# Moving the loads and sums of a sixth modulation vector from an MLP half to the attention stage of an eight-core float32 kernel

**Profile.** The page is one execution under the profiler, slowest core; times in us unless marked ns, Lnnn a source line. Parts: engine busy times, 40 slices in busy tenths (PEclk is TensorE's granted clock), DMA queues, the critical chain, the costliest instruction groups (busy, mean ns, idle before and its releaser), DMA issues.

```text
span 584.4 us, 9049 instructions; the slowest of 8 cores (576.8 to 584.4 us)
## 1 busy us (share of the span) xinstructions
PE 523.9 (90%) x3401; PEld 396.9 (68%) x3401; DVE 395.6 (68%) x743; ACT 287.6 (49%) x672; POOL 102.3 (18%) x115
## 2 busy tenths in 40 slices
PE   4999999999997999999999999999999777776764
PEld 4776667566766988999999899988678652221221
DVE  3888887577896657997897887878251586434333
ACT  4748343382464548999996454445452122111112
POOL 1000000210320211443340010012200052233300
PEclk9999999999998999999999999999999966555555
DMA  8969755367220597999999899993883569999993
GB/s 234 276 219 299 227 169 171 119 191 230 85 73 0 150 320 232 306 308 306 273 298 317 282 319 301 302 322 128 228 288 92 200 192 324 330 336 335 336 331 125
DMA packets 33627, 139.87 MB, mean 239 GB/s; under 512 B 3877, under 2 KB 4144, under 8 KB 29296
## 3 DMA queue, kind: packets, MB, share of 16 engines
q1 hardware_dynamic: 27648, 100.68, 54.9%
q0 software_dynamic: 5648, 38.26, 20.2%
q10 hardware_dynamic: 288, 0.36, 0.3%
HBM read 139.15 MB, written 0.13 MB: 238 GB/s over the span
## 4 chain that ended last, share of the span: by engine, by line
PE 64%; DMA 16%; DVE 13%; ACT 4%; issue 3%; SPq 0%; ACTq 0%; DVEq 0%
PE psum L555 17%; DMA experts<-in_experts,expert_i 14%; PE psum L554 8%; PE psum L511 6%; PE psum L513 6%; PE psum L512 6%; PE psum L656 3%; DMA ring<-in_tiles 2%; PE psum L636 2%; DVE w_lo L1541 2%; PE psum L826 1%; PE psum L1125 1%; PE psum L621 1%; PE psum L1017 1%; PE psum L1008 1%
## 5 line engine op out<-in xcount | busy, mean ns | idle before, releaser
L555 PE MATMUL psum<-ff,w_hi 128*128 128x448 f32 x256 | 81.0, 374 | 0.2 <-DVE w_lo L1541 0.2
L555 PE MATMUL psum<-h,w_hi 128*128 128x448 f32 x256 | 79.9, 375 | 0.0
L511 PE MATMUL psum<-h,w_hi 128*128 128x256 f32 (+1 forms) x256 | 77.0, 301 | 1.1 <-DVE w_lo L1541 0.8
L1541 DVE TENSOR_TENSOR w_lo<-ring,w_hi 128x512 fp32r<-128x512 f32 x98 | 65.9, 713 | 16.9 <-ACT w_hi L1156 16.5
L2048 DVE CUSTOM_DVE_ANT_0 experts<-experts,psum 128x1024 f32<-128x1024 f32 x32 | 39.0, 1221 | 54.8 <-DMA experts<-in_experts,expert_i 52.0
L512 PE MATMUL psum<-h,w_hi 128*128 128x256 f32 (+1 forms) x256 | 72.0, 281 | 0.0
L513 PE MATMUL psum<-h,w_lo 128*128 128x256 f32 (+1 forms) x256 | 71.9, 281 | 0.0
L554 PE MATMUL psum<-ff,w_lo 128*128 128x224 f32 x248 | 66.6, 268 | 0.2 <-DVE w_lo L1541 0.2
L1156 ACT CAST w_hi<-ring 128x512 fp32r<-128x512 f32 x100 | 57.7, 618 | 14.6 <-PE psum L513 8.6
L554 PE MATMUL psum<-h,w_lo 128*128 128x224 f32 x224 | 60.2, 269 | 0.1
L1541 DVE TENSOR_TENSOR w_lo<-ahead,w_hi 128x512 fp32r<-128x512 f32 x72 | 48.1, 705 | 16.1 <-ACT w_hi L1156 14.7
(11 more groups left out here) (368 smaller groups left out, 996.5 us busy)
## 6 DMA issues: line engine op xcount, KB each, us to landing
ring<-in_tiles SPq DMA_DIRECT2D x71, 512.0 KB, 7.1
ahead<-in_tiles SPq DMA_DIRECT2D x68, 512.0 KB, 7.3
more_ring<-in_tiles SPq DMA_DIRECT2D x49, 512.0 KB, 7.0
const<-in_const POOLq DMA_DIRECT2D x1, 1504.0 KB, 9.4
mixT<-in_x SPq DMA_DIRECT2D x2, 512.0 KB, 8.8
const<-in_const POOLq DMA_DIRECT2D x2, 512.0 KB, 7.9
xT<-in_x_kept SPq DMA_DIRECT2D x1, 896.0 KB, 8.2
ks<-in_filt_w POOLq DMA_DIRECT2D x1, 512.0 KB, 7.0
```

Source lines behind the costliest of these rows:

```text
L511: mm(out, weight[0], moving[0], start=start, stop=False, skip_group_check=skip)
L555: step = mm(banks[bank][:, 0:2 * KEPT], w[0], both, start=begin, stop=last and c == DC - 1)
L1541: tt(w_lo[:, turn(j) % 2, half(n)], tile_of(j)[:, half(n)], w_hi[:, turn(j) % 2, half(n)], ALU.subtract).then_inc(rest_by_vector, 1)
```

**Starting point.**

| what | before |
|---|---|
| median of 3 runs | 582.36 us |
| the profiled execution, its own time | 585.7 us |
| its slowest core, first to last instruction (span) | 584.4 us, core 3 |
| spans of the 8 cores | 576.8 to 584.4 us |
| busy: TensorE, VectorE, ScalarE, GpSimd | 90%, 68%, 49%, 18% of the span |
| read from device memory | 139.15 MB a core, 238 GB/s over the span |

**Task.**

```python
mod = einsum('bd,de->be', silu(c), w_ada) + b_ada
sh1, sc1, g1, sh2, sc2, g2 = split(mod, 6)
h = rmsnorm(x, norm1_g) * (1 + sc1) + sh1
q, k, v, u = split(h @ w_in, 4)
x = x + g1 * (concat([dilated_attention(q, k, v), multiscale_pool(u)]) @ w_out)
h2 = rmsnorm(x, norm2_g) * (1 + sc2) + sh2
x = x + g2 * peer_ffn(h2)
return rmsnorm(x, final_g)
```

**Patch.** The sixth vector is moved as a whole, and its tables with it:

```diff
-ADA_AFTER += [("mlp_out", n) for n in (1, 2, 6, 7, 9, 10, 12, 13, 15, 16, 20, 21, 23, 24, 26, 27, 29, 30)]
-SUM_AFTER = [("mix", 19), ("out", 5), ("mlp_in", 18), ("mlp_out", 4), ("mlp_out", 18), ("pool_in", 0)]
+ADA_AFTER += [("mlp_out", n) for n in (1, 2, 6, 8, 10, 12, 14, 16, 18, 20)]
+ADA_AFTER += [("kq", n) for n in (1, 2, 3, 4, 5, 6)] + [("value2", n) for n in (0, 1)]
+SUM_AFTER = [("mix", 19), ("out", 5), ("mlp_in", 18), ("mlp_out", 4), ("mlp_out", 22), ("out2", 7)]
```

TensorE (the sum leaves `pool_in` and stands behind `out2`; the warm-up matmuls there go from bank 7, which the sum now uses, to bank 5, and one group of 7 becomes 3):

```diff
         whole_tokens(PLACE["pool_in", 0], 0, 2, P)
-        sum_ada(N_MOD - 1)
...
-        nc.tensor.wait_ge(mod_copied, N_MOD)
         tokens_tile(PLACE["value2", 0], 0, 6, KEPT_BLOCK)
...
             step.then_inc(tile_used, 2)
-        keep_busy(7, 7)
+        sum_ada(N_MOD - 1)
+        keep_busy(5, 3)
         row_norm(0)
-        keep_busy(7, 7)
+        keep_busy(5, 7)
         nc.tensor.wait_ge(x_rows_ready, 2)
...
-        keep_busy(7, 3)
+        keep_busy(5, 3)
```

ScalarE (the copy of the sum):

```diff
         round_tile(PLACE["value2", 0])
-        copy_mods("pool_in", 0)
         nc.scalar.wait_ge(att_peak, 1)
...
         root_rows(0)
+        copy_mods("out2", 7)
         load_table(ACT.Exp)
```

VectorE (the adds in the `kq` and `value2` loops; the bias row of g2 leaves the place ahead of the row norm and stands behind the copy of `h2T`; the last stage waits for it):

```diff
         for n in range(DC):
             if 0 < n < HC - 1:
                 rest_tile(PLACE["kq", n + 1])
+            for a in ada_after("kq", n):
+                add_ada(a)
...
-        rest_tile(base + 1)
-        rest_tile(base + 2)
+        for n in range(2):
+            rest_tile(PLACE["value2", n + 1])
+            for a in ada_after("value2", n):
+                add_ada(a)
...
-        nc.vector.wait_ge(mod_copied, N_MOD)
-        add_mod_row(gain2_row, 3, row_consts[:, 1, :]).then_inc(gain_ready, 1)
+        nc.vector.wait_ge(mod_copied, N_MOD - 1)
...
-        nc.vector.wait_ge(gain_ready, 2)
+        nc.vector.wait_ge(gain_ready, 1)
...
+        nc.vector.wait_ge(mod_copied, N_MOD)
+        add_mod_row(gain2_row, 3, row_consts[:, 1, :]).then_inc(gain_ready, 1)
...
         nc.vector.wait_ge(expert_used, STAGES * FETCHES)
+        nc.vector.wait_ge(gain_ready, 2)
```

More of the change, by code:

```diff
@@ L104 @@
 STREAM = {name: PLACE[name, 0] for name in ("mix", "out", "mlp_in", "mlp_out", "kq", "pool_in", "value2", "out2", "peer_q")}
-WHOLE = [*(PLACE["ada", n] for n in range(N_ADA)), *range(STREAM["kq"] + HC, STREAM["value2"]), *range(STREAM["out2"], N_TILES)]
+WHOLE = [*(PLACE["ada", n] for n in range(N_ADA)), *(PLACE["kq", n] for n in range(HC, DC)),
+         *(PLACE["pool_in", n] for n in range(4)), *range(STREAM["out2"], N_TILES)]
 SPLIT = [j for j in range(N_TILES) if j not in WHOLE]
@@ L1033, in tensor_program @@
         for k in range(2, 4):
-            whole_tokens(base + k, k, 2, P)
-        base = STREAM["value2"]
-        nc.tensor.wait_ge(mod_copied, N_MOD)
-        tokens_tile(base, 0, 6, KEPT_BLOCK)
+            whole_tokens(PLACE["pool_in", k], k, 2, P)
+        tokens_tile(PLACE["value2", 0], 0, 6, KEPT_BLOCK)
         nc.tensor.wait_ge(attention_copied, HC + 3)
@@ L1040, in tensor_program @@
         window_sums()
-        tokens_tile(base + 1, 1, 6, KEPT_BLOCK)
+        tokens_tile(PLACE["value2", 1], 1, 6, KEPT_BLOCK)
         nc.tensor.wait_ge(att_divided, 1)
@@ L1045, in tensor_program @@
         pool()
-        tokens_tile(base + 2, 2, 6, KEPT_BLOCK)
+        tokens_tile(PLACE["value2", 2], 2, 6, KEPT_BLOCK)
         nc.tensor.wait_ge(att_biased, 2)
         turn_x()
-        tokens_tile(base + 3, 3, 6, KEPT_BLOCK)
+        tokens_tile(PLACE["value2", 3], 3, 6, KEPT_BLOCK)
         nc.tensor.wait_ge(x_rows_ready, 1)
@@ L1054, in tensor_program @@
         attend()
-        base = STREAM["out2"]
         for n, (part, k) in enumerate(OUT2_TILES):
             nc.tensor.wait_ge(out2_h_ready, HC if k >= 2 else HC + 1)
-            j = base + n
+            j = PLACE["out2", n]
             nc.tensor.wait_ge(*loaded_at(j))
@@ L1095, in tensor_program @@
             for k in range(4):
-                own_rows(base + 4 * g + k, k, banks[4 + g], h2T, P)
+                own_rows(PLACE["peer_q", 4 * g + k], k, banks[4 + g], h2T, P)
                 if g and k == 0:
@@ L1445, in scalar_program @@
                 copy_own(n + 2)
-        nc.scalar.wait_ge(tile_used, used_at(base + DC - 1))
+        nc.scalar.wait_ge(tile_used, used_at(PLACE["kq", DC - 1]))
         nc.scalar.copy(q_rows[:, 0:P], banks[3][:, 0:P]).then_inc(attention_copied, 1)
-        base = STREAM["pool_in"]
         nc.scalar.wait_ge(rows_turned, 1)
@@ L1452, in scalar_program @@
         load_table(ACT.Exp)
-        round_tile(base + 4)
-        copy_mods("pool_in", 0)
+        round_tile(PLACE["value2", 0])
         nc.scalar.wait_ge(att_peak, 1)
@@ L1458, in scalar_program @@
                 accum_out=stats[:, 1, i:i + 1]).then_inc(att_exp, 1)
-        nc.scalar.wait_ge(tile_used, used_at(base + 3))
+        nc.scalar.wait_ge(tile_used, used_at(PLACE["pool_in", 3]))
         nc.scalar.copy(up_rows[:, :], banks[2][:, :]).then_inc(attention_copied, 1)
-        base = STREAM["value2"]
-        round_tile(base + 1)
+        round_tile(PLACE["value2", 1])
         nc.scalar.wait_ge(windows_summed, 1)
         nc.scalar.copy(mixed[:, :, :], banks[0][:, 0:P].rearrange("p (g n) -> p g n", g=HC)).then_inc(mixed_ready, 1)
-        round_tile(base + 2)
+        round_tile(PLACE["value2", 2])
         nc.scalar.wait_ge(probs_turned, 1)
@@ L1468, in scalar_program @@
         load_table(ACT.Sqrt)
-        round_tile(base + 3)
+        round_tile(PLACE["value2", 3])
         nc.scalar.wait_ge(windows_summed, 2)
@@ L1475, in scalar_program @@
         nc.scalar.copy(x_rows[:, :], banks[4][:, 0:QUARTER]).then_inc(x_rows_ready, 1)
-        base = STREAM["out2"]
-        nc.scalar.wait_ge(tile_used, used_at(base - 1))
+        nc.scalar.wait_ge(tile_used, used_at(PLACE["value2", 3]))
         for k in range(2):
@@ L1502, in scalar_program @@
         for g in range(4):
-            nc.scalar.wait_ge(tile_used, used_at(base + 4 * g + 3))
+            nc.scalar.wait_ge(tile_used, used_at(PLACE["peer_q", 4 * g + 3]))
             nc.scalar.copy(pq_rows[:, g, :], banks[4 + g][:, 0:P]).then_inc(pq_copied, 1)
@@ L1970, in vector_program @@
         ts(stats[:, 0, :], stats[:, 0, :], -1.0, None, ALU.mult).then_inc(att_peak, 1)
-        rest_tile(base + 4)
+        rest_tile(PLACE["value2", 0])
         nc.vector.wait_ge(att_exp, PARITIES)
```

36 lines of the change are left out of this document (10 added, 26 removed).

**Effect.** The edit hardly moved the run time (-0.27%).

The changed kernel takes 580.89 us, the median of 20 runs, against 582.35 us before, also of 20. The ratio is 0.9973, with a 95% interval of 0.9965 to 0.9982: 1.57 us less, between 1.0 and 2.0. The forecast was 581.7 us, in a range of 580.3 to 583.1. So the time lies in the range, at more than twice the gain forecast. The near end of the interval, 0.18%, lies just inside that line. In some executions, whatever the kernel, the cores of one half of the chip show a lower granted clock and take 20 us or more longer; the ratios leave such executions out, and where nearly all were of that kind (e5 to e8) no ratio is given.

A forecast was written before the change was run, and what follows sets the result against it. PE was taken to set the pace in the MLP's second half and from `kq` to `out2`, the DMA nearly full at the experts. -0.57 - 0.07 = -0.64 us gave 581.7 us, range 580.3 to 583.1; below 581.2 counted as faster.

The forecast's parts named there:

- the vanished wait: Rival: PE's 1.07 us wait in `peer_q` 8 vanishes as the stream shifts, giving 580.65 us; chance 0.15.
- the MLP half: MLP's second half loses eight adds and eight transfers; PE's two `w_lo` waits may only shift: 0, bounds 0 and -0.4 us.
- The sum leaves `pool_in`: Eight rows of `sum_ada` leave PE's chain in `pool_in`, and nothing else waits there: -0.57 us.
- Behind `out2`: Between `out2` and the norm's matmul, the sum and three warm-ups replace seven warm-ups: -0.07 us, bounds 0 and -0.14.
- VectorE in `kq` and `value2`: The moved product and adds fit VectorE's idle time, with 2.1 us of slack before the scores: 0.
- The transfers: Eight tiles move behind 403 us; the DMA needs 256 GB/s up to `peer_q` 9 and gives at least 286: 0.
- ScalarE and the gain row: Behind the norm, ScalarE's copy of the sum and VectorE's bias row fit idle times of 2.77 and 2.85 us: 0.
- The wait without a cause: PE's unexplained 1.07 us inside `peer_q` 8, perhaps a late instruction fetch: 0, bounds -1.07 and +0.8 us.
- growing to core 4's size: Rival: the wait in `peer_q` 8 grows to core 4's 1.9 us, adding 0.8, to 582.5 us; chance 0.05.
- The late transfers: Rival: SP's row of 22 fetches up to `peer_q` 9 runs at 240 GB/s, 2.9 us late, 584.6 us; chance 0.05.
- the saving that comes back: Rival: behind `out2` the sum's 0.57 us stands on the path again, at most 582.4 us; chance 0.10.
- the fallen clock: Rival: PE's granted clock drops before the experts, doubling work from 447.8 to 459.7: about +9, 591 us; chance 0.02.

The follow-up runs named there:

- e5: The kernel before, unchanged, run again on the second chip of the experiments: 601.69 us, no ratio given.
- e8: The changed kernel with its last eight `peer_q` tiles loaded with 128 of 1024 columns; no ratio given, `peer_q` to the first MAX8 6.29 or 6.30 us.
- e3: The changed kernel with no warm-ups in place of three between the sum and the norm's matmul: ratio 0.9980 to the kernel before.
- e6: The changed kernel, run again on the second chip; no ratio given, cores with a mean clock above 0.90 took 576.6 us.
- e4: The changed kernel with 26 warm-ups ahead of `kq` issued as 13 of twice the width: ratio 0.9984 to the kernel before.

**Why the prediction came out as it did.**

The sum of the forecast was -0.64 us. What the stages show is -1.42, and the measured -1.57 (-1.0 to -2.0) holds it. That the time still lies in the range is in part luck: its low end had been set by the vanished wait (-1.07) and the 0.4 of the MLP half, and not by a gain of 0.70 there.

- *The sum leaves `pool_in`*: forecast -0.57, measured -0.72 on every core of four profiles. The 0.57 was the sum's own rows. The other 0.15 is the transposition behind it: 0.26 with the sum ahead of it (L1029) and 0.11 without (L1021). The rows from one `pool_in` tile to the next hold both, 419.73 - 416.99 = 2.74 and 416.95 - 414.93 = 2.02. Why the transposition is shorter there was not tested.
- *Behind `out2`*: forecast -0.07 between bounds of 0 and -0.14, measured 0. The norm's matmul starts 0.14 sooner behind `out2` and takes 0.13 longer from idleness. That the sum is covered there, which was the step's point, held, and e3 shows it.
- *The MLP half*: this is the step that failed. It said **0** with a bound of -0.4, because the two waits "lie at a place that the change may only shift". They went, and the half lost 0.70, of which they were 0.62. Both halves of the step were wrong: the listed idle was read as the cost, where the spacing of the starts gives it, and the new spacing of the ten adds that stay (9 and 10 become 8 and 10) was not looked at, though the first lines of the diff have it.
- *VectorE in `kq` and `value2`*: no wait, as forecast. The slack was 1.38 and not 2.1.
- *The transfers*: no wait, as forecast. PE's waits name no DMA, and the full DMA was at 317 GB/s, clear of the 256 at which it would have decided. The point itself was not tried.
- *ScalarE and the gain row*: no wait behind them, as forecast.
- *The wait without a cause*: 0 was right on the pair e5 and e6, and is open over all profiles, as said there. The account was right in that the wait is bound to the stream. The reading of the bound was wrong: the 0.2 of core 1 and one of core 4's two waits stand at the second place, off the path to the choice, and core 4 had 1.34 at the first. So growing to core 4's size was +0.3 and not +0.8. "Both ends of the fetch move alike" isn't what makes it 0: its size differs from core to core and run to run, between nothing and 1.35 us on the path.

Of the rivals, the vanished wait gave nearly the measured time, 580.65. It didn't vanish, as 4 of 8 cores of the changed kernel's profile still have it on the path, up to 1.12 us; that it is rarer is not excluded. The late transfers, the saving that comes back and the fallen clock are not what happened. The last was also priced low: 10.8 us of work at half the clock add 10.8, not 9.

Three things stay open: whether the change makes the wait on the path rarer, and two that were not tried. A kernel with the old places of everything and only the adds behind tiles 9 and 10 spaced anew would show whether the 0.70 us can be had without the change. Nor was the changed kernel compared with e3 or e4 directly, so whether a version beats it isn't shown.

**What to carry to other kernels.**

When adds or loads are moved by a table, compare where the ones that stay have gone too: a wait that a profile shows twice in a long stage can come from one unlucky neighbour, and its price is the spacing of PE's starts against the usual one, not the idle time in brackets. To tell effects of half a microsecond from scatter, compare the length of a stage on all eight cores of one profile before timing anything. Work placed behind a wait that something else sets, as the sum is behind `out2`, costs nothing up to that wait; one run without the cover and one with too much of it show how far it reaches.

**What had not been expected of the hardware.**

PE can stand still for 0.2 to 2.5 us in a run of short matmuls at fixed places of its instruction stream, 128 rows apart, while the DMA is full of weight tiles: the places moved by 26 rows in the work when the stream was 26 weight loads shorter, which took the wait off the path on all 16 cores, and no core waited when the DMA share around them was 0.14 in place of 0.90. A PE matmul of one column took 0.38 us from idleness and 0.12 to 0.25 behind other work. And the last stage, from the chosen experts to the end, differed by 2.4 us in its mean over the cores between two profiles of the same kernel (115.53 and 113.16 us), more than the whole effect studied here.
